# Two attention Blocks: the turned mem kept in SBUF for the second Block, gate and rank columns as one chunk

**Profiler page.** The page is one execution under the profiler, slowest core; times in us unless marked ns, Lnnn a source line. Parts: engine busy times, 40 slices in busy tenths (PEclk is TensorE's granted clock), DMA queues, the critical chain, the costliest instruction groups (busy, mean ns, idle before and its releaser), DMA issues. The chain is left out here.

```text
span 1473.7 us, 20412 instructions
## 1 busy us (share of the span) xinstructions
PE 1432.7 (97%) x8107; PEld 1171.8 (80%) x8107; DVE 1014.4 (69%) x1397; ACT 839.3 (57%) x1250; POOL 97.7 (7%) x171
## 2 busy tenths in 40 slices
PE   6999899989999999999999999999999999999998
PEld 5888688878888877788887888887778778788886
DVE  6788587876556676665557666577898887766555
ACT  6646474645455554554445554458777777455443
POOL 8000000000000000000000000000230510000000
PEclk9999899999999999999999999999999999999999
DMA  7443353344565465565555556545443432565552
GB/s 234 148 139 109 119 190 124 118 131 155 187 199 173 172 213 171 161 202 194 180 192 177 199 182 191 180 159 175 150 123 94 133 104 88 157 200 177 195 182 103
DMA packets 166509, 238.78 MB, mean 162 GB/s; under 512 B 19778, under 2 KB 112608, under 8 KB 166416
## 3 DMA queue, kind: packets, MB, share of 16 engines
q1 hardware_dynamic: 164448, 233.08, 48.7%
q0 software_dynamic: 1904, 4.40, 1.1%
q10 hardware_dynamic: 64, 0.02, 0.0%
HBM read 235.89 MB, written 1.57 MB: 161 GB/s over the span
## 5 line engine op out<-in xcount | busy, mean ns | idle before, releaser
L226 DVE TENSOR_TENSOR w_lo<-raw,w_hi 128x1024 fp32r<-128x1024 f32 (+1 forms) x296 | 508.7, 1741 | 176.0 <-ACT w_hi L208 175.2
L208 ACT ACTIVATE w_hi<-raw 128x1024 fp32r<-128x1024 f32 (+1 forms) x296 | 427.2, 1461 | 193.7 <-DMA raw<-in_ffn_w_gate_up 139.7
L244 PE MATMUL A<-w_hi,x_hi 128*128 128x512 f32 (+1 forms) x640 | 261.2, 408 | 6.2 <-DVE w_lo L226 2.8
L246 PE MATMUL A<-w_hi,x_lo 128*128 128x512 f32 (+1 forms) x640 | 248.1, 388 | 0.0
L245 PE MATMUL A<-w_lo,x_hi 128*128 128x512 f32 (+1 forms) x640 | 247.4, 387 | 0.0
L244 PEld LDWEIGHTS A<-w_hi,x_hi 128*128 128x128 f32 x640 | 121.0, 189 | 38.2 <-DVE x_lo L409 6.7
L246 PEld LDWEIGHTS A<-w_hi,x_lo 128*128 128x128 f32 x640 | 120.8, 189 | 25.6
L244 PE MATMUL A<-w_hi,ffn_ffn_hT_hi 128*128 128x512 f32 x352 | 138.7, 394 | 0.0
L652 ACT ACTIVATE ffn_ffn_e<-ffn_ffn_z 128x512 f32<-128x512 f32 x44 | 27.8, 632 | 194.6 <-DVE ffn_ffn_z L686 194.6
L245 PE MATMUL A<-w_lo,ffn_ffn_hT_hi 128*128 128x512 f32 x352 | 138.4, 393 | 0.0
L245 PEld LDWEIGHTS A<-w_lo,x_hi 128*128 128x128 f32 x640 | 121.3, 189 | 20.9 <-issue 0.7
(11 more groups left out here) (385 smaller groups left out, 2119.3 us busy)
## 6 DMA issues: line engine op xcount, KB each, us to landing
raw<-in_ffn_w_gate_up SPq DMA_DIRECT2D x176, 512.0 KB, 4.6
raw<-in_ffn_w_down SPq DMA_DIRECT2D x88, 512.0 KB, 4.0
raw<-in_w_in SPq DMA_DIRECT2D x52, 512.0 KB, 4.5
raw<-in_gdn_w_in SPq DMA_DIRECT2D x48, 512.0 KB, 4.5
raw<-in_sc_w_in SPq DMA_DIRECT2D x24, 512.0 KB, 4.4
raw<-in_w_out SPq DMA_DIRECT2D x16, 512.0 KB, 4.4
raw<-in_gdn_w_out SPq DMA_DIRECT2D x16, 512.0 KB, 4.2
raw<-in_w_mem_kv SPq DMA_DIRECT2D x8, 512.0 KB, 7.8
```

The lines of the kernel that those rows point to most:

```text
L208: ins = act.activation(net.w_hi[:, v % RING, part], net.raw[:, v % RING, part], ACT.Copy)
L226: ins = dve.tensor_tensor(net.w_lo[:, v % RING, part], net.raw[:, v % RING, part], net.w_hi[:, v % RING, part].bitcast(F32), ALU.subtract)
L244: pe.matmul(out, xh, hi[:, k, c, :], start=start and k == 0, stop=False)
L246: mm = pe.matmul(out, xl, hi[:, k, c, :], start=False, stop=stop and k == nk - 1)
```

**Starting point.**

| what | value |
|---|---|
| median of 3 runs | 1475.39 us (1473.96 to 1476.26) |
| the profiled execution, its time | 1475.67 us |
| its span in the trace | 1473.7 us |
| PE busy | 1432.7 us, 97% |
| DVE busy | 1014.4 us, 69% |
| ACT busy | 839.3 us, 57% |
| mean granted TensorE clock | 0.994 |

**Reference program.**

```python
h = rms_norm(x, g_pre[l])
u = h @ w_in[l]                                   # 1024 x 3344
(qa, ka, va, ga, qb, kb, vb, gb, rb, qm, gm) = jnp.split(u, split_idx, axis=-1)
z = rb @ w_gate_up[l] + b_gate_up[l]              # rb: 16 columns
log_a = jax.nn.log_sigmoid(z) / GATE_TEMP         # decay of the gated linear attention
ob = gla_attention(qb_h, kb_h, vb_h, log_a);  ob = rms_norm(ob) * silu(gb)   # gb: 256 columns
mkv = rms_norm(mem, g_mem[l]) @ w_mem_kv[l]       # the same mem in both Blocks, another gain
...
x = x + jnp.concatenate([oa, ob, om], axis=-1) @ w_out[l]
```

**Patch.** The first Block copies its transposed mem banks from PSUM into a new tile `memT` (`keep:n`, ACT), and rounds and splits its own mem by way of `tmp` (`gain`, `round`, `rest`), as the x path does. The second Block has no load and no transposes of mem: during the first Block's last output units ACT and DVE make its `mem_hi` and `mem_lo` out of `memT` (`next:hi:k`, `next:lo:k`), and it takes the first Block's `r_mem`. `gb` and `rb` become one chunk `gr` of 272 columns in two units of 4 x 272, ahead of `b`; the rank columns are transposed from its output (`turn:rb`) after its evacuation. The other steps keep their order. The two Blocks now have a list each.

```diff
-CHUNKS = {"b": (2048, 512), "gb": (2560, 256), "rb": (2816, 16), "m": (2832, 512), ...
+CHUNKS = {"b": (2048, 512), "gr": (2560, 272), "m": (2832, 512), ...
 (FIRST_ORDER; SECOND_ORDER has no keep and no next steps)
-    mempre rms:mem hi:2:0 hi:2:1 lo:2:0 lo:2:1
+    mempre keep:0 keep:1 keep:2 keep:3 rms:mem hi:2:0 hi:2:1 lo:2:0 lo:2:1
...
-    unit:rb:0:0 hi:3:1 lo:3:0
-    unit:rb:0:1 evac:mem
-    unit:rb:0:2 hi:4:0 hi:4:1
-    unit:rb:0:3 evac:rb lo:3:1 norm1:mk turn:rb lo:4:0
+    unit:gr:0:0 hi:3:1 lo:3:0
+    unit:gr:0:1
+    unit:gr:0:2 hi:4:0 hi:4:1
+    unit:gr:0:3 lo:3:1 lo:4:0
+    unit:gr:1:0 evac:mem
+    unit:gr:1:1
+    unit:gr:1:2
+    unit:gr:1:3 evac:gr turn:rb
     unit:b:0:0
-    unit:b:0:1
+    unit:b:0:1 norm1:mk
     unit:b:0:2 hi:5:0 lo:4:1 hi:5:1 lo:5:0
     unit:b:0:3 z norm2:mk
     unit:b:1:0 lo:5:1
     unit:b:1:1 decay
     unit:b:1:2
-    unit:b:1:3 hi:6:0 hi:6:1 lo:6:0 evac:b hi:7:0 hi:7:1 lo:6:1
-    unit:gb:0:0
-    unit:gb:0:1
-    unit:gb:0:2 kexp turn:qkb
-    unit:gb:0:3 evac:gb hi:8:0 hi:8:1 hi:9:0 lo:7:0 lo:7:1
+    unit:b:1:3 hi:6:0 hi:6:1 lo:6:0 evac:b hi:7:0 hi:7:1 lo:6:1 kexp turn:qkb hi:8:0 hi:8:1 hi:9:0 lo:7:0 lo:7:1
     unit:m:0:0 turn:mk
...
-    out:0:0:1
+    out:0:0:1 next:hi:0 next:hi:1 next:hi:2 next:hi:3 next:lo:0 next:lo:1 next:lo:2 next:lo:3
     out:0:0:3 add:0
     out:1:0:0
-    out:1:0:1 lo:21:0 lo:21:1
+    out:1:0:1 next:hi:4 next:hi:5 next:hi:6 next:hi:7 next:lo:4 next:lo:5 next:lo:6 next:lo:7 lo:21:0 lo:21:1
     out:1:0:2
-    out:1:0:3 add:1 nextmem
+    out:1:0:3 add:1
 (Pre)
+    def kept_round(self, act, k, turned):
+        act.activation(self.x_hi[:, k, :], turned[:, k, :], ACT.Copy, scale=self.g[:, k:k + 1]).then_inc(self.hi.sem, 1)
+    def kept_rest(self, dve, k, turned):
+        dve.wait_ge(*self.hi(k + 1))
+        dve.scalar_tensor_tensor(out=self.x_lo[:, k, :], in0=turned[:, k, :], scalar=self.g[:, k:k + 1],
+                                 in1=self.x_hi[:, k, :].bitcast(F32), op0=ALU.mult, op1=ALU.subtract)\
+           .then_inc(self.lo.sem, 1)
 (Block.pool)
-            pool.wait_ge(*self.prev.misc_done(len(self.misc)))
-            pool.dma_start(self.cat[:, :, :], self.mem_dram).then_inc(self.mem_loaded.sem, 16)
 (Block.pe, the turn of rb)
-                    pe.wait_ge(*self.xpre.r_ready(1))
-                    parts = [net.r[:, :].unsqueeze(2).to_broadcast([P, TT, RANK])]
+                    pe.wait_ge(*self.evacuated(2 * self.evacs.index("gr") + 2))
+                    parts = [self.y["gr"][:, :, 256:272]]
 (Block.act, mempre of the first Block; DVE has gain and rest in place of rest_bank)
-                self.mempre.round_bank(act, 0)
+                self.mempre.round(w, 0)
...
+            elif step[0:2] == ("next", "hi") and self.next is not None:
+                if step[2] == "0":
+                    act.wait_ge(net.unit_used, self.u_out + 2)
+                self.next.mempre.kept_round(act, int(step[2]), self.memT)
+            elif kind == "keep" and self.prev is None:
+                ...
+                act.activation(self.mempre.part(self.memT, n), bank, ACT.Copy).then_inc(net.mem_kept, 1)
...
+                elif step[1] == "mem":
+                    self.r_mem = self.prev.r_mem
```

More of the change, by code:

```diff
@@ L110, in __init__ @@
         self.first_params = self.sem("first_params")
-        self.mem_rounded = self.sem("mem_rounded")
+        self.mem_kept = self.sem("mem_kept")
         self.first_hi, self.first_lo = self.sem("first_hi"), self.sem("first_lo")
@@ L327, with __init__ @@
 class Pre:
-    def __init__(self, net, name, g, before, x=None, x_hi=None, x_lo=None, direct=False):
+    def __init__(self, net, name, g, before, x=None, x_hi=None, x_lo=None, root=True):
         self.net, self.g = net, g
@@ L338, in __init__ @@
             self.groups = [(0, 0), (1, 0), (0, 1), (1, 1)]
[L339 to L343, removed]
+        self.turned = net.shared_sem("pre_turned", 4 if root else 0)
+        self.gained = net.shared_sem("pre_gained", 4 if root else 0)
+        self.hi = net.shared_sem("pre_x_hi", 4 if root else KT)
+        self.lo = net.shared_sem("pre_x_lo", 4 if root else KT)
+        self.r_ready = net.shared_sem("pre_r", int(root))
         self.x = net.x if x is None else x
@@ L737 @@
 CLAMP = -43.0
-CHUNKS = {"b": (2048, 512), "gb": (2560, 256), "rb": (2816, 16), "m": (2832, 512), "qa": (0, 512), "ka": (512, 512),
+CHUNKS = {"b": (2048, 512), "gr": (2560, 272), "m": (2832, 512), "qa": (0, 512), "ka": (512, 512),
           "va": (1024, 512), "ga": (1536, 512)}
-BLOCK_ORDER = """
+FIRST_ORDER = """
+    mempre keep:0 keep:1 keep:2 keep:3 rms:mem hi:2:0 hi:2:1 lo:2:0 lo:2:1
+    unit:mem:0:0
+    unit:mem:0:1
+    unit:mem:0:2
+    unit:mem:0:3
+    unit:mem:1:0 rms:x hi:3:0 xpre
+    unit:mem:1:1
+    unit:mem:1:2
+    unit:mem:1:3
+    unit:gr:0:0 hi:3:1 lo:3:0
[6 more added lines that the diff above has]
+    unit:gr:1:3 evac:gr turn:rb
+    unit:b:0:0
+    unit:b:0:1 norm1:mk
+    unit:b:0:2 hi:5:0 lo:4:1 hi:5:1 lo:5:0
+    unit:b:0:3 z norm2:mk
+    unit:b:1:0 lo:5:1
+    unit:b:1:1 decay
+    unit:b:1:2
+    unit:b:1:3 hi:6:0 hi:6:1 lo:6:0 evac:b hi:7:0 hi:7:1 lo:6:1 kexp turn:qkb hi:8:0 hi:8:1 hi:9:0 lo:7:0 lo:7:1
+    unit:m:0:0 turn:mk
+    unit:m:0:1 hi:9:1
+    unit:m:0:2
+    unit:m:0:3 spread lo:8:0 gate1:b lo:8:1
+    unit:m:1:0
+    unit:m:1:1 levels:0:0
+    unit:m:1:2
+    unit:m:1:3 evac:m lo:9:0
+    unit:qa:0:0 gate1:m norm1:qm
+    unit:qa:0:1 lo:9:1
+    unit:qa:0:2 hi:10:0 hi:10:1 hi:11:0 hi:11:1 levels:0:1 lo:10:0 lo:10:1
+    unit:qa:0:3 hi:12:0
+    unit:qa:1:0
+    unit:qa:1:1
+    unit:qa:1:2 levels:0:2
+    unit:qa:1:3 hi:12:1 lo:11:0 glav:0 norm2:qm lo:11:1 glav:1 levels:1:0 turn:qm evac:qa hi:13:0 lo:12:0
+    unit:ka:0:0 norm1:qa
+    unit:ka:0:1
+    unit:ka:0:2
+    unit:ka:0:3 hi:13:1 hi:14:0 levels:1:1 norm2:qa
+    unit:ka:1:0
+    unit:ka:1:1
+    unit:ka:1:2 levels:1:2
+    unit:ka:1:3 lo:12:1 lo:13:0 hi:14:1 glav:2 glav:3 evac:ka scores:8
+    unit:va:0:0
+    unit:va:0:1
+    unit:va:0:2 gcopy pturn:8 lo:13:1 turn:qa0 hi:15:0 hi:15:1 norm1:gla norm1:ka
+    unit:va:0:3 pturn:9 pv:8 scores:10 norm2:gla norm2:ka lo:14:0 lo:14:1
+    unit:va:1:0
+    unit:va:1:1 turn:qa1 gate2:b
+    unit:va:1:2
+    unit:va:1:3 turn:ka0 gate2:m hi:16:0 pv:9 evac:va pturn:10 hi:16:1 scores:0
+    unit:ga:0:0
+    unit:ga:0:1 lo:15:0 turn:ka1
+    unit:ga:0:2 pturn:11 gfin
+    unit:ga:0:3 lo:15:1 pv:10 pturn:0 hi:17:0 hi:17:1 scores:2 pv:11 pturn:1 join:1 jgate:1
+    unit:ga:1:0
+    unit:ga:1:1
+    unit:ga:1:2 lo:16:0 cturn:2 cturn:3 lo:16:1
+    unit:ga:1:3 evac:ga pv:0 pturn:2 pv:1 pturn:3 gate1:a gate_ln gate_exp lo:17:0 scores:4 gate2:a pv:2 pv:3
+    out:0:1:0
+    out:0:1:1
+    out:0:1:2 pturn:4 join:2 hi:18:0 hi:18:1 lo:17:1 pturn:5 scores:6
+    out:0:1:3 jgate:2
+    out:1:1:0 lo:18:0 lo:18:1
+    out:1:1:1 pv:4 pturn:6 cturn:0 pv:5 pturn:7 pv:6 pv:7 join:3 jgate:3 hi:19:0 hi:19:1
+    out:0:0:0
+    out:0:0:2 cturn:1 hi:20:0
+    out:1:1:2
+    out:1:1:3 hi:20:1 hi:21:0 hi:21:1 lo:19:0 lo:19:1 lo:20:0 lo:20:1
+    out:0:0:1 next:hi:0 next:hi:1 next:hi:2 next:hi:3 next:lo:0 next:lo:1 next:lo:2 next:lo:3
+    out:0:0:3 add:0
+    out:1:0:0
+    out:1:0:1 next:hi:4 next:hi:5 next:hi:6 next:hi:7 next:lo:4 next:lo:5 next:lo:6 next:lo:7 lo:21:0 lo:21:1
+    out:1:0:2
+    out:1:0:3 add:1
@@ L745 @@
+""".split()
+SECOND_ORDER = """
     mempre rms:mem hi:2:0 hi:2:1 lo:2:0 lo:2:1
@@ L854, in __init__ @@
         self.b_gate = net.vectors("b_gate_up", l)
-        self.steps = [tuple(x.split(":")) for x in BLOCK_ORDER]
+        self.steps = [tuple(x.split(":")) for x in (SECOND_ORDER if l else FIRST_ORDER)]
         self.norms = [x[1] for x in self.steps if x[0] == "norm1"]
@@ L864, in __init__ @@
         s = lambda n, total: net.shared_sem(f"block_{n}", total)
-        self.mem_loaded, self.small_loaded = s("mem_loaded", 16 if l else 0), s("small_loaded", 32)
+        self.small_loaded = s("small_loaded", 32)
         self.evacuated = s("evacuated", 2 * len(self.evacs))
@@ L889, in __init__ @@
             if x[0] == "unit" and x[3] == "0":
-                net.sizes.append(KT * CHUNKS[x[1]][1] if x[1] in ("gb", "rb") else 4 * 512)
+                net.sizes += [4 * (CHUNKS[x[1]][1] if x[1] == "gr" else 512)]
             elif x[0] == "out" and x[3] == "0":
@@ L895, in tensors @@
     def tensors(self, net):
+        own = net.sb("memT", [P, KT, T])
+        self.memT = own if self.prev is None else self.prev.memT
         self.y = {c: net.sb(f"y_{c}", [P, TT, w]) for c, w in
-                  (("mem", 512), ("b", 512), ("gb", 256), ("m", 512), ("qa", 512),
+                  (("mem", 512), ("b", 512), ("gr", 272), ("m", 512), ("qa", 512),
                    ("ka", 512), ("va", 512))}
@@ L904, in tensors @@
         self.qbT, self.kbT = net.sb("qbT", [P, T]), net.sb("kbT", [P, T])
-        self.y_rb = net.sb("y_rb", [RANK, T])
         self.rbT = net.sb("rbT", [RANK, T])
@@ L928, in tensors @@
```

(81 more changed lines are left out.)

**Effect.** New time over old: 1.012, so slower.

The changed kernel took 1491.82 us, the median of 4 runs (1489.29 to 1495.41), against 1474.68 us before: a ratio of 1.012, 95% interval 1.0093 to 1.0146, or 17.1 us slower. The profiled execution took 1495.41 us with a span of 1493.4 us; the one before had a span of 1473.7 us, so the two traces differ by 19.7 us. The profiled execution is the slowest of the four, so its trace shows 2.6 us more than the medians differ by.

The account below looks back on a forecast made before the run. PE, busy 97% of the span, was taken to bound the kernel. Terms of -7 - 4.8 + 17.2 + 3 gave +8.4 us, cut to +5.5 for overlap and slack: 1481 us forecast, range 1473 to 1487.

Parts of the forecast that it names:

- The handover between the Blocks: Between the Blocks: PE starts the second Block's mem work at about 167.3 instead of 173.36, 6 us gained.
- plus 1 for the clock: Between the Blocks: about 1 us more gained, as the clock falls for less long.
- The work taken off PE: In each Block: rb's 24 and gb's 48 matmuls become 48 slightly longer ones, saving about 2.4 us, 4.8 in all.
- The waits inside the Blocks: PE's new stalls from gr to b and at m: 8.6 us lost a Block, 17.2 in all.
- 3 ahead of b in the first: First Block: ACT's keep copies and wait for DVE's gains delay the columns, leaving 3 us more stall before b.
- The wait for b's low part: Before b: lo:4:1 comes only behind DVE's copy of rb and norm1:mk, 0.3 + 1.3 + 1.2 us.
- m's for lo:6:1: Before m: gb no longer covers the decay chain, so m stalls 2.8 us a Block.
- The levels: In m: they wait about 1.3 us a Block for the DVE multiplications that make their tiles.
- sum of +8.4: Whole kernel: gains of 7 and 4.8 us against losses of 17.2 and 3 us, a net slowdown.
- slack behind may absorb some: Behind the stalls: spare time, with partial overlap of the stalls, was to lower the loss from +8.4 to +5.5 us.

**Why the prediction was wrong.**

The direction held, the size did not: 1481 (1473 to 1487) was forecast and 1491.8 measured. The main cause of the 17.1 us: `gr` as one chunk ahead of b, with the other steps where they were, makes PE wait, and PE's clock falls to 1.2 GHz behind the waits. The merged chunk alone made the kernel 18.8 us slower (1492.96 against 1474.16), the kept mem alone 3.3 us faster (1470.9).

The steps of the forecast, one by one:

- The handover between the Blocks, put at 6 us gained plus 1 for the clock. Right in its mechanism: without the second load of mem the weights land earlier, and PE starts the second Block's mem units at 182.73 in place of 173.36 although it comes 15.2 us late out of the first Block's m: 5.8 us gained. The extra 1 for the clock did not come in this trace: 13 matmuls behind it run at 1.2 GHz, 12 before. It did come with the kept mem alone, where PE stood for 2.29 us and none ran slow.
- The work taken off PE, put at 4.8 us. Nothing contradicts it: 272-column matmuls start 0.126 us apart, so gr's 48 take 6.0 us, against 2.7 for rb and 5.8 for gb.
- The waits inside the Blocks, put at 17.2 us for both, plus 3 ahead of b in the first. The sum came close, 20.8 us in the trace against 2.6 before (18.2 more), but partly by luck. The wait for b's low part behind the turn of rb and `norm1:mk` was read rightly (0.96 + 3.04 us measured), and so was m's for lo:6:1, which came with one for the evacuation of b (1.45 + 0.62, put at 2.8). The levels, PE's 32 small matmuls in m's second unit, waited 0.67 and 0.70 us and not 1.3. What the prediction did not see is a wait inside gr: it needs a second bank, which mem's output holds until ACT evacuates it behind hi:4:1 (4.07 and 1.09 us). The 3 us for the longer mem path came in part in that wait: with the merged chunk alone it was 2.05 us in the first Block, and b started 4.3 us earlier. With the evacuation of mem moved up alone the kernel took 1487.8 us, 4.0 less.
- The step that failed is the one from waits to time. The losses were priced at the length of the waits alone ("17.2 + 3"), with no term for the clock behind them, though the trace before showed 12 slow matmuls behind the 7.18 us at the handover, and the gains had such a term. In the first Block b ran at a granted clock of 0.79 and took 14.7 us in place of 11.8; over both Blocks the slow matmuls cost 9.1 us, of which 5.0 are in b, 1.2 in gr and 2.9 behind the levels. With 13 unused matmuls put into the wait ahead of b, the clock stayed at 1.00 and the kernel took 1484.61 us, 7.2 less than the changed one, with no wait removed. This shows the cause for b's part; that the slow matmuls behind the levels also come from the waits ahead of them is not shown. The Trainium skill, "TensorE: Matmul & The Clock Gate", section "What's actually happening", says that the throttled state is the default and that activity releases it; this case agrees, as b at 0.79 and at 1.00 with and without the filling shows.
- Then the sum of +8.4 was cut to +5.5 because "slack behind may absorb some". PE was busy for 101.0 of the 101.8 us between the evacuation of the second Block's m and its last add to x, so there was almost no slack: the changed trace is 19.7 us late at the first of these points and 18.3 at the second.

With the missing term the account of the changed kernel's trace, its slowest execution, is -5.8 - 4.8 + 18.2 + 9.1 = 16.7 us, against 18.3 between the traces at the end of the second Block and 17.1 in the medians. The remaining 1.6 us of the traces are not attributed.

Why the order makes the waits: every engine takes its steps in the order of its list. The Trainium skill, "PSUM — Partial Sum Buffer", section "Engine vs sequencer instructions", says that the queues of ScalarE and VectorE are strictly first in, first out and that matmuls start in program order. The trace agrees: DVE sat idle for 6.91 us ahead of the turn of rb while lo:4:1, the half of a low part that b needed, stood behind it. With lo:4:1 alone moved up the kernel took 1485.67 us, 6.2 less than the changed one. With all the steps around gr, b and m refitted it took 1477.17, which is 14.7 less, but still 2.4 above the kernel before. What no order tried here won back is gb's cover for the decay chain: in that trace PE waits 2.90 us ahead of the levels, and the granted clock is 0.83 in the 20 us around it.

**What to carry to other kernels.**

When a saturated engine's work is moved, walk its own list again and ask at each step which bank, which evacuation and which operand it needs and where the other engines' lists produce them; work that is taken away may have been the cover of a chain on other engines. Price each new wait of PE twice: its length, and the slow matmuls behind it (here 1.4 to 2.7 us behind each stop of 3 us ahead of b). Give no discount for slack where the engine is busy in nearly the whole stretch behind.

**What the runs showed of the hardware.**

The clock fell behind short stops. In the changed kernel, behind 0.96 and 3.04 us with two small transposes between, 12 to 14 matmuls of 512 columns ran at 1.2 GHz, and in the kernel with the steps refitted, behind the single stop of 2.90 us ahead of the levels their 32 small matmuls took 3.42 us in place of 2.00, with 8 slow matmuls of 512 columns to follow (13 in the second Block). A similar stop does not always cost the same: ahead of b the merged chunk alone, with the same 3.05 us, had 8 in the first Block and 7 in the second. Nor does every fall stand behind a stop: with the steps refitted, 7 matmuls of 512 columns ran slow from 244.78 us on, right behind 32 small matmuls and four transposes, with no wait listed near them. Unused matmuls in a wait of 3 us, 13 of them in each Block, were worth more than they cost (7.2 us faster), as the wait was there anyway.
